# Order of the loads at the start of the down projection in a one-core decoder block

**Profiler page.** The page is one execution under the profiler, slowest core; times in us unless marked ns, Lnnn a source line. Parts: engine busy times, 40 slices in busy tenths (PEclk is TensorE's granted clock), DMA queues, the critical chain, the costliest instruction groups (busy, mean ns, idle before and its releaser), DMA issues.

```text
span 1893.4 us, 23394 instructions
## 1 busy us (share of the span) xinstructions
PE 1831.8 (97%) x9124; PEld 1536.0 (81%) x9124; DVE 860.0 (45%) x1428; ACT 639.5 (34%) x1166; POOL 784.2 (41%) x575
## 2 busy tenths in 40 slices
PE   8999999999999999999988999999999999999995
PEld 6888888978888988788877888778888888788884
DVE  2323333242501127544554635665545554656447
ACT  2314132242300144544543103655444444211222
POOL 3221222122222223332332366687767776243344
PEclk9999999999999999999999999999999999999998
DMA  5110212023244115522333442422222231754422
GB/s 182 45 45 29 83 46 89 23 84 123 99 136 144 51 52 202 165 87 69 124 116 112 141 182 90 155 68 82 97 89 68 78 100 53 262 196 165 157 100 89
DMA packets 178280, 202.52 MB, mean 107 GB/s; under 512 B 16316, under 2 KB 129132, under 8 KB 178172
## 3 DMA queue, kind: packets, MB, share of 16 engines
q1 hardware_dynamic: 144332, 139.94, 23.0%
q10 hardware_dynamic: 33840, 61.10, 9.3%
HBM read 149.10 MB, written 51.90 MB: 106 GB/s over the span
## 4 chain that ended last, share of the span: by engine, by line
PE 88%; DVE 5%; ACT 2%; POOL 2%; issue 1%; DMA 1%; SPq 1%; ACTq 0%; DVEq 0%; POOLq 0%
PE psum_all L839 26%; PE psum_all L841 25%; PE psum_all L840 25%; PE psum_all L1079 1%; PE psum_all L878 1%; PE psum_all L1063 1%; PE psum_all L1081 1%; PE psum_all L1080 1%; PE psum_all L916 1%; PE psum_all L912 1%; DVE pT_lo L1262 1%; PE psum_all L914 1%; PE psum_all L1052 1%; PE psum_all L1051 1%; PE psum_all L1049 1%
## 5 line engine op out<-in xcount | busy, mean ns | idle before, releaser
L728 POOL CAST w_hi<-w_raw 128x512 fp32r<-128x512 f32 (+8 forms) x117 | 116.5, 996 | 765.8 <-PE psum_all L841 717.2
L730 POOL TENSOR_TENSOR w_lo<-w_raw,w_hi 128x512 fp32r<-128x512 f32 (+8 forms) x117 | 280.0, 2393 | 9.5
L839 PE MATMUL psum_all<-xT_hi,w_hi 128*128 128x512 f32 (+1 forms) x528 | 209.2, 396 | 1.6 <-DVE xT_lo L1262 1.6
L841 PE MATMUL psum_all<-xT_hi,w_lo 128*128 128x512 f32 (+1 forms) x528 | 206.7, 391 | 0.0
L840 PE MATMUL psum_all<-xT_lo,w_hi 128*128 128x512 f32 (+1 forms) x528 | 206.3, 391 | 0.0
L839 PE MATMUL psum_all<-t_hi,w_hi 128*128 128x512 f32 x352 | 138.0, 392 | 4.7 <-DVE psum_all L1729 3.7
L840 PE MATMUL psum_all<-t_lo,w_hi 128*128 128x512 f32 x352 | 137.6, 391 | 0.0
L841 PE MATMUL psum_all<-t_hi,w_lo 128*128 128x512 f32 x352 | 137.5, 391 | 0.0
L772 POOL TENSOR_TENSOR w_lo<-s_sb,w_hi 128x512 fp32r<-128x512 f32 x88 | 112.7, 1293 | 44.0 <-ACT w_hi L2147 44.0
L839 PE MATMUL psum_all<-w_hi,xT_hi 128*128 128x256 f32 (+2 forms) x448 | 126.3, 282 | 0.0
L840 PE MATMUL psum_all<-w_lo,xT_hi 128*128 128x256 f32 (+2 forms) x448 | 125.2, 279 | 0.0
(11 more groups left out here) (489 smaller groups left out, 4416.1 us busy)
## 6 DMA issues: line engine op xcount, KB each, us to landing
w_raw<-in_w_up_dram SPq DMA_DIRECT2D x44, 512.0 KB, 3.9
f_raw<-d_f SPq DMA_DIRECT2D x44, 512.0 KB, 3.5
w_raw<-in_w_in_dram SPq DMA_DIRECT2D x16, 1024.0 KB, 5.2
d_f<-up_g SPq DMA_DIRECT2D x44, 256.0 KB, 3.8
w_raw<-in_w_down_dram SPq DMA_DIRECT2D x22, 512.0 KB, 4.5
w_raw<-in_w_out_dram SPq DMA_DIRECT2D x8, 1024.0 KB, 5.1
x_tok<-in_x_dram SPq DMA_DIRECT2D x8, 512.0 KB, 7.7
w_raw<-in_w_in_dram SPq DMA_DIRECT2D x8, 512.0 KB, 5.6
```

What stands on the lines that cost most here:

```text
L728: wc.done(nc.gpsimd.tensor_copy(w_hi[b][:, w], w_raw[b][:, w]))
L730: low = nc.gpsimd.tensor_tensor(w_lo[b][:, w], w_raw[b][:, w], w_hi[b][:, w].bitcast(F32), ALU.subtract)
L839: pe.matmul(out_ap, ah, bh, start=start and i == 0, stop=False, skip_group_check=more)
L841: last = pe.matmul(out_ap, al, bh, start=False, stop=stop and i == len(terms) - 1, skip_group_check=more)
```

**Starting point.**

- time, median of 3 runs: 1895.13 us
- time of the profiled execution: 1895.13 us
- its span: 1893.4 us
- TensorE matmul busy: 1831.8 us (97%)
- VectorE busy: 860.0 us (45%)
- GpSimd busy: 784.2 us (41%)
- ScalarE busy: 639.5 us (34%)
- DMA, mean: 107 GB/s
- share of TensorE in the chain of work that ended last: 88%

**Task.**

```python
h = _layernorm(DN_ALPHA * h + mixed, ln1_g[l], ln1_b[l])

u = h @ w_up[l]
u = lax.conv_general_dilated(u, conv_w[l][:, None, :], ...) + conv_b[l]     # causal, width 3
u_gate, u_val = u[..., :D_FF], u[..., D_FF:]                               # D_FF = 2816
f = (jax.nn.silu(u_gate) * u_val) @ w_down[l]
h = _layernorm(DN_ALPHA * h + f, ln2_g[l], ln2_b[l])
```

**Change tried.** SyncE now issues the four stores of the last pair ahead of the whole loop over the weight slots, so ahead of the load of slot 2 and of the four `f_raw` loads of i = 0 and 1. The load of slot 2 moves to its place in the loop, behind those four loads. ScalarE issues all eight `z_tok` loads at i = 1, right behind the gain and bias, and not one for each i from 1 to 8. VectorE applies gain and bias to row t at i = t + 3 instead of i = t + 4.

```diff
@@ SyncE
             for u in range(2):
                 sp.wait_ge(f_out[u], 32 * (PAIRS - 1))
-            sp.wait_ge(w_split, down0 + 1)
-            slot_load(down0 + 2)
+            for u in range(2):
+                for half in (1, 0):
+                    f_store(PAIRS - 1, u, half)
             for i in range(FT):
-                if i >= 3:
+                if i >= 2:
                     sp.wait_ge(w_split, down0 + i - 1)
                     slot_load(down0 + i)
-                if i == 2:
-                    for u in range(2):
-                        for half in (1, 0):
-                            f_store(PAIRS - 1, u, half)
                 for q in (2 * i + 8, 2 * i + 9):
@@ VectorE
-                if 4 <= i < 4 + TT:
-                    t = i - 4
+                if 3 <= i < 3 + TT:
+                    t = i - 3
                     ve.wait_ge(ln_in, 32)
                     ve.wait_ge(row_in[t], 32)
@@ ScalarE
                 if i == 1:
                     ac.dma_start(ln1_gt[:, :], ln1_g[0].partition_broadcast(P)).then_inc(ln_in, 16)
                     ac.dma_start(ln1_bt[:, :], ln1_b[0].partition_broadcast(P)).then_inc(ln_in, 16)
-                if 1 <= i <= TT:
-                    ac.dma_start(z_tok[:, i - 1, :], d_h[(i - 1) * P:i * P, :]).then_inc(row_in[i - 1], 16)
+                    for t in range(TT):
+                        ac.dma_start(z_tok[:, t, :], d_h[t * P:(t + 1) * P, :]).then_inc(row_in[t], 16)
```

**Predicted.** The prediction took TensorE to bound the stretch, with nothing to win and a 4 us loss at slot 2: 1895 + 4 = 1899 us, 8 times in 10 between 1894 and 1905.

**Outcome.** The kernel now needs 0.57% more time.

The changed kernel took 1908.76 us (median of 16 runs, 1901.74 to 1915.22) against 1896.9 us before (median of 16 runs, 1894.06 to 1905.02). The ratio is 1.0057, with a 95% interval of 1.0041 to 1.0073: slower by 10.8 us (7.8 to 13.8); the medians lie 11.9 us apart. The profiled execution of the changed kernel took 1904.95 us with a span of 1903.2 us, so the two spans differ by 9.8 us.

What follows compares the result with a forecast made beforehand.

Steps and rivals of the forecast that it cites:

- Nothing to win: From 1636 us TensorE is busy in all its windows, so earlier loads and affine rows have nothing to shorten.
- Slot 2 as the victim: At weight slot 2: its load, issued near 1641.6, lands at 1656, so TensorE starts it at about 1660.5, 6 us late.
- the even share: SyncE's and ScalarE's queues share bandwidth evenly: slot 2 lands after about 5 MB, 14.5 us later; TensorE starts 6 us late.
- I take 4 us: Loss taken for slot 2, between 6 us late and nothing lost: 1895 + 4 = 1899 us.
- a case in which SyncE's queue gets most of the bandwidth: At slot 2: its load lands at 1649 and nothing is lost; no separate chance given.
- Slot 3 and later: Slot 3 has a whole slot's time to follow, so the loss at slot 2 isn't repeated.

**Why the prediction was wrong.**

**The main cause.** The kernel became 10.8 us slower because the load of weight slot 2 landed too late. It was issued 20 us later than before, behind four `f_raw` loads in SyncE's queue, while ScalarE's queue was emptying 5 MB of gain, bias and `z_tok`, and it took 14.8 us to land. TensorE, which has nothing else to do at that point, stood for 7.9 us until the slot was split, and restarted at a low clock, which cost 2.2 us more. Both the late place in SyncE's queue and the burst of `z_tok` loads in ScalarE's are needed for the loss: with the load put back ahead of the last stores the kernel took 1896.11 us, with it between the stores and the `f_raw` loads 1898.13 us, with the `z_tok` loads spread again 1896.42 us, and 1896.9 to 1897.8 us was the time before. With VectorE's part alone undone it still took 1908.16 us.

**Nothing to win: right.** The prediction held that TensorE was busy throughout, so that earlier loads and affine rows had nothing to shorten. None of the variants came out faster than the kernel before by more than the interval.

**Slot 2 as the victim: right, but its start to the digit was luck.** Forecast: landing 14.5 us after the issue, start of slot 2 at 1660.5. The trace: 14.8 us and 1660.53. The second figure fits only because TensorE reached slot 2 at 1652.7 in this execution, and not at 1654.5 as in the trace that the forecast was read from, for the most part since its last wait in the up projection was 2.3 us and not 3.7. That is no effect of the change, and it moved the loads along with it: with VectorE's part undone that wait was 3.8 us, TensorE reached slot 2 at 1656.2 and still waited 7.5 us there. Counted from the moment TensorE is through with slot 1, slot 2 was forecast to start 6.0 us late and started 7.9 us late.

In the landing two errors cancelled: the DMA engines moved 414 GB/s and not 345, but 6.1 MB (14.8 us times 414 GB/s) and not 5 MB went through before the slot was in. ScalarE's queue moved 2.65 MB of them, close to the even share of 2.5 that was forecast. SyncE's moved 3.47 MB and not 2.5, in part because the last two stores, counted as done by then, were still in flight when the load was issued at 1640.41 (they landed at 1642.0 and 1644.2). On this the Trainium skill, page "DMA: Bandwidth & Descriptors", section "Issuing engines are not separate DMA queues", says that transfers begun by different engines run on the same 16 DMA engines and interleave. The trace agrees: with two full queues the same 0.5 MB load took 14.8 us, with the `z_tok` loads spread again 8.1 us, and in the kernel before 4.5 us in the median.

**The step that failed: the size of the loss, "I take 4 us".** The sum in which the two queues share the bandwidth evenly gave 6 us. The prediction then mixed it with a case in which SyncE's queue gets most of the bandwidth and nothing is lost. That case did not occur: ScalarE's queue kept 2.65 of the 6.12 MB, and even with no `f_raw` ahead of it the load took 10.0 us beside the eight `z_tok` loads. The value of the even share should have stood. It was itself too small, 6.0 us where the gap was 7.9: against TensorE, the load was issued 0.6 us later than forecast (the four `f_raw` loads held it for 2.1 us and not 1.3), it took 0.3 us longer to land, and TensorE started 5.3 us after the landing and not 4.4, as the split took 5.2 us; with VectorE's gain and bias rows moved back out of its way the split took 3.5. And one term was missing: TensorE restarted slowly, with a granted clock of 0.61 in the five microseconds behind the wait, which cost 2.2 us. A slow restart could be read in the trace before: after the 3.7 us wait that ended at 1624.35 its first matmuls came 0.43 us apart and not 0.23. With 10.0 us instead of 4 the forecast would have been 1905 us from the median quoted beforehand, or 1907 us from that of the 16 runs.

**Slot 3 and later: right.** The loss is not repeated: from 1673.76 to the last two slots the distance between the two traces stays at 8.2 us.

**The range.** Its upper end, 1905 us, left no room for the even share plus a slow restart. The runs of the kernel before alone lie up to 11 us apart.

**What to carry to other kernels.**

The early issue of slot 2's load cost nothing here and left a reserve of 3.6 us between the end of its split and TensorE's need of it. Before such a load is moved back in a queue, work out its landing from all bytes that will be in flight at that time in all queues, stores included, not from its usual landing time (4.5 us here in the median, against 14.8). Loads whose results are wanted much later (here `z_tok`, at i = 3 to 10) belong behind those with a near deadline, or spread out. When a wait is put in front of a busy TensorE, allow for a slow restart: here 2.2 us on 7.9.

**What the runs showed of the hardware.**

- The DMA engines carried 402 to 419 GB/s for 20 us (1636 to 1656 us) with a mix of loads and stores of 0.25 to 0.5 MB from two queues; from 1636 to 1641 us the kernel before had 345.
- The two full queues did not always share alike. From 1644 to 1652 us of the changed kernel, with loads in both, SyncE's moved 1.74 MB and ScalarE's 1.60. With the load issued straight behind the last stores, SyncE's moved 1.33 MB in 10.0 us and ScalarE's 2.77. Why is not shown.
- Whether the clock falls behind a short wait is not the same in every execution: the 2.29 us wait ahead of the last two slots is there in all six traces, and behind it the granted clock was reduced in three of them (0.57 to 0.61 over 4 us) and full in the three others. Behind the waits of 7.7 and 7.5 us it was reduced both times.
- VectorE and GpSimd slowed each other. In the changed kernel the gain and bias rows that ran beside the splits of slots 2 and 3 took 2.06 and 3.24 us instead of 1.2 each. The cast of slot 2, beside a split of `f_raw` and the gain row on VectorE, took 1.93 us; with the rows put back to i = t + 4, and VectorE idle at that moment, it took 1.04. The Trainium skill, page "SBUF — State Buffer", section "Who interferes with whom", says that a VectorE instruction with two inputs in SBUF contends with a GpSimd instruction that reads SBUF, and these rows agree.
- Not tried: the `z_tok` burst with SyncE's old order in full, that is with the last stores and the `f_raw` loads where they were before.
